# Six sets of expert weight buffers instead of four in a two-layer RWKV, attention and expert trunk

### Which function is being tuned?

```python
def forward(h):
    for i in range(2):
        mix = rwkv7_time_mix(h) if i == 0 else swa_sink_attention(h)
        h = layer_norm(ALPHA * h + mix, ln_mix_g[i], ln_mix_b[i])
        scores = sigmoid(h @ router)                    # 64 experts, group-limited top 8
        gate = scores[idx] / sum(scores[idx]) * 2.5
        routed = sum(gate * ((silu(h[tok] @ w_gate[e]) * (h[tok] @ w_up[e])) @ w_down[e]))
        shared = (silu(h @ sh_gate) * (h @ sh_up)) @ sh_down
        h = layer_norm(ALPHA * h + shared + routed, ln_ffn_g[i], ln_ffn_b[i])
    return h[16:]
```

### Which lines change?

There are 18 slots in six sets. The six ring slots, nine in the arena, and three more in the arena, of which two (15 and 16) first hold the shared gate and up weights. `ORDER` says which slots make up the sets. Expert loads are put into SyncE's order within the end of RWKV (eleven, then two and two) and within attention (six, then five and four); each waits for what last used its slot. The last three wait for the shared expert's up product. Residual sums are formed in `h` itself and not in an extra buffer. The scatter buffers are two instead of four. The second half of the shared gate and up products runs before expert 0 except for the last quarter, which follows it, and the shared down product runs within experts 1 to 3. The loop's body holds 12 experts instead of 8, with 8 ahead of it and 8 behind it.

```diff
-UNROLL = 8
-HEAD = 5
-TAIL = 3
-SETS = 4
+UNROLL = 12
+HEAD = 8
+TAIL = 8
+SETS = 6
+FIXED = 3 * SETS
+ORDER = (2, 3, 6, 7, 8, 9, 10, 11, 12, 13, 14, 4, 5, 0, 1, 15, 16, 17)
...
         def plan_experts(l):
-            for s in range(RING, 3 * SETS):
-                slot_free[s] = (rv if l == 0 else av).end()
+            if l == 0:
+                for slot in range(RING, 15):
+                    slot_free[slot] = rv.at(f"y_{NCH - 1}")
+            else:
+                for slot in range(RING, 12):
+                    slot_free[slot] = end_dve[0].end()
+                for slot in (12, 13):
+                    slot_free[slot] = av.at("add4")
+                slot_free[14] = av.at(f"add{LAST}")
+            for slot in (15, 16, 17):
+                slot_free[slot] = moe_pe[l].at("su1")
...
-        ysc = [view(8736 + 1024 * b, D, rows=SLOTS) for b in range(4)]
+        ysc = [view(6272 + 1024 * b, D, rows=SLOTS) for b in range(2)]
...
+        slots = [ring[:, i, :] for i in range(RING)] + [view(8704 + SLOT * i, SLOT) for i in range(5)] \
+            + [view(21760 + SLOT * i, SLOT) for i in range(4)] + [view(SLOT * i, SLOT) for i in range(3)]
+        shared_w = [slots[15], slots[16], lnrow[:, :, :].rearrange("p a b -> p (a b)")]
...
+        def mm_shared_down(pe, l, u):
+
+            r0, n = TILES[u // 2]
+            if u >= 2:
+                pe.wait_ge(*moe_dve[l].at("sd", u - 2))
+            for j in range(2):
+                m = nc.tensor.matmul(ps[0:n, bS[u % 2], :], shm[:, j, r0:r0 + n],
+                                     shared_w[2][:, D * j + 512 * (u % 2):][:, 0:512], start=(j == 0), stop=(j == 1))
+            m.then_inc(*moe_pe[l].step("sd", u))
...
-            keep_busy(SPARE_BANK[1], 4)
+            pe.wait_ge(*moe_act[l].at("sg0"))
+            mm_shared(pe, l, "sg1", range(KC))
+            pe.wait_ge(*moe_dve[l].at("sm0"))
+            mm_shared(pe, l, "su1", range(KC // 2))
             pe_turn_x(pe, L, l, (0, 0))
 
             def body(e):
                 pe_expert(pe, L, l, e)
                 if early(e, 0):
-                    pe.wait_ge(*moe_act[l].at("sg0"))
-                if early(e, 2):
-                    pe.wait_ge(*moe_dve[l].at("sm0"))
-                if isinstance(e[0], int) and e[1] < 4:
-                    mm_shared(pe, l, ("sg1", "su1")[e[1] // 2], range(KC // 2 * (e[1] % 2), KC // 2 * (e[1] % 2) + KC // 2))
+                    mm_shared(pe, l, "su1", range(KC // 2, KC))
+                if early(e, 1):
+                    pe.wait_ge(*moe_dve[l].at("sm1"))
+                    pe.wait_ge(shared_loaded[2], 16 * (l + 1))
+                if isinstance(e[0], int) and 1 <= e[1] <= 3:
+                    for u in (2 * e[1] - 2, 2 * e[1] - 1):
+                        mm_shared_down(pe, l, u)
...
             for l in range(2):
-                sp.wait_ge(*(rp.at(f"y_{NCH - 1}") if l == 0 else av.at(f"neg{LAST}")))
-                for j, w in enumerate((I["shared_w_gate"], I["shared_w_up"])):
-                    sp.dma_start(shared_w[j], w[l].rearrange("(p k) n -> p (k n)", k=KC)).then_inc(shared_loaded[j], 16)
                 set_main(l)
+                if l == 0:
+                    sp_enter(sp, main, l, *range(11))
+                    shared(l, 0, rv.at("res0_2"))
+                    sp_enter(sp, main, l, 11, 12)
+                    shared(l, 1, rp.at("o1_1"))
+                    sp_enter(sp, main, l, 13, 14)
+                else:
+                    static("qkv")
+                    sp.wait_ge(bias_loaded, 16 * 15)
+                    sp_enter(sp, main, l, *range(2, 8))
+                    static("ao")
+                    sp_enter(sp, main, l, 0, 1, 8, 9, 10)
+                    shared(l, 0, ap.at(f"sc{LAST}"))
+                    shared(l, 1, ap.at(f"pv{LAST}"))
+                    sp_enter(sp, main, l, 11, 12, 13, 14)
+                sp_enter(sp, main, l, 15, 16, 17)
                 sp_experts(sp, main, l)
...
-                for u in range(6):
-                    r0, n = TILES[u // 2]
-                    for j in range(2):
-                        m = mm_(ps[0:n, SD_BANKS[u], :], shm[:, j, r0:r0 + n],
-                                shared_w[2][:, D * j + 512 * (u % 2):][:, 0:512], start=(j == 0), stop=(j == 1))
-                    m.then_inc(*st.step("sd", u))
```

More of the change, by code:

```diff
@@ L165, in view @@
             return v
+        headrow = view(31000, D)
+        headones, up16, up16d, low16 = (view(32024 + P * i, P) for i in range(4))
+        blocks = view(32536, 6, BLOCK)
+        notfirst = view(32920, T)
+        headcol = view(33192, 2 * (KC - 1) + 2 * HEADS)
+        headnorm = view(33238, QUARTER)
         routed = [nc.dram_tensor(f"routed{l}", (T * TOPK, D), F32, kind="Internal").ap() for l in range(2)]
@@ L193, in hybrid_trunk @@
         route_consts = sem("route_consts")
-        slot_loaded = [sem(f"slot_loaded{s}") for s in range(3 * SETS)]
+        slot_loaded = [sem(f"slot_loaded{s}") for s in range(FIXED)]
         def chunk_ids(t):
@@ L410, in hybrid_trunk @@
             down, y_a, y_v = sem("down_done"), sem("y_scaled_act"), sem("y_scaled_dve")
-            scattered = [sem(f"scattered{b}") for b in range(4)]
+            scattered = [sem(f"scattered{b}") for b in range(2)]
             base, slot_base, entry_free = 0, None, None
@@ L432, in plan_experts @@
         def plan_experts(l):
-            for s in range(RING, 3 * SETS):
-                slot_free[s] = (rv if l == 0 else av).end()
+            if l == 0:
[9 more added lines that the diff above has]
+                slot_free[slot] = moe_pe[l].at("su1")
             main_slots.append((list(slot_count), list(slot_free)))
             done = (l + 1) * E
-            for s in range(3 * SETS):
-                slot_count[s] += 16 * (E // SETS)
-                slot_free[s] = (main.down if s % 3 == 2 else main.gu, done)
+            for i, slot in enumerate(ORDER):
+                slot_count[slot] += 16 * len(range(i // 3, E, SETS))
+                slot_free[slot] = (main.down if i % 3 == 2 else main.gu, done)
         plan_experts(0)
-        n = 0
-        for q in (4, 5, 0, 1, 2, 3):
-            plan("attn", f"qkv{q}", n % RING, [(slot3(n % RING), w_split(I["attn_w_qkv"][0], 256 * q, 256))],
+        for q, slot in zip((4, 5, 0, 1, 2, 3), (2, 3, 4, 5, 0, 1)):
+            plan("qkv", f"qkv{q}", slot, [(slot3(slot), w_split(I["attn_w_qkv"][0], 256 * q, 256))],
                  ap.at("qa") if q == 0 else ap.at("qb", 2 * q - 1) if q < 4 else ap.at("kvf"))
[L446 to L450, removed]
+        for q, slot in zip(range(4), (4, 5, 0, 1)):
+            plan("ao", f"ao{q}", slot, [(slot3(slot), w_nat(I["attn_w_o"][0], 256 * q, 256))],
+                 ap.at("o0_0" if q < 2 else "o0_1"))
         plan_experts(1)
@@ L500, in hybrid_trunk @@
               view(UX + 1344, KC, T), A[2]]
-        few_o = [view(UX, D, rows=META), view(25440, D, rows=META)]
+        few_o = [view(0, D, rows=META), view(32390, D, rows=META)]
         par = small[:, 0:56]
@@ L614, in hybrid_trunk @@
         scattered_count = nc.sync.alloc_register("scattered_count")
[L616 to L625, removed]
@@ L637, in hybrid_trunk @@
[L637 to L650, removed]
@@ L666, in hybrid_trunk @@
[L666 to L688, removed]
+        mhT = view(4096, KC, T)
+        xs = [view(18944 + 512 * b, 4 * P) for b in range(4)]
+        stage = [view(18944, D), view(19968, D), view(6272, D)]
@@ new lines, in hybrid_trunk @@
+        hot = [view(20992 + 384 * b, NT, 2 * SLOTS) for b in range(2)]
+        ysc = [view(6272 + 1024 * b, D, rows=SLOTS) for b in range(2)]
+        hidT = [view(8320 + 128 * b, 2, SLOTS) for b in range(2)]
+        silu = view(8576, 2, SLOTS)
+        xgT = view(29952, KC, SLOTS)
+        guc = view(30464, 2 * P)
+        values = view(30720, NT, E * 3)
+        posm = view(31296, NT, E)
+        iota_s = view(31488, 2, 2 * SLOTS)
+        sidx = [view(31744 + b, 1, rows=SLOTS, dt=I32) for b in range(INDICES)]
@@ new lines, in hybrid_trunk @@
+        gate_s = [view(31756 + b, 1) for b in range(INDICES)]
+        gidx = [view(31768 + b, 1, dt=I32) for b in range(INDICES)]
+        row_at = view(31780, 1)
+        shm = view(31784, 2, T)
+        shid = view(32328, 2, T)
+        score = view(32872, NT, E)
+        choice = view(33064, NT, E)
+        gsc = view(33256, NT, GROUPS)
+        grank = view(33280, NT, GROUPS)
+        top8 = view(33304, NT, 8)
+        gsum = view(33328, NT)
+        grec = view(33331, NT)
+        most = view(33334, 1)
@@ new lines, in hybrid_trunk @@
+        tokid = view(33335, NT)
+        dest8 = view(33338, NT)
+        tok2 = view(33341, NT)
+        tie = view(33344, GROUPS, GROUPS)
+        sel = view(33408, NT, E)
+        tie2i = view(33600, 4 * SLOTS + NT, dt=I32)
+        top2 = view(7296, NT, GROUPS * 8)
+        cmp1 = view(7488, NT, GROUPS, GROUPS)
+        cmp2 = view(7680, NT, GROUPS, GROUPS)
```

(100 more changed lines are left out.)

115 lines of the change are left out of this document (40 added, 75 removed).

### What did one profiled run look like?

How to read it: one execution, slowest core, us unless ns; L and a number is a source line. 1 busy time by engine, 2 the same in 40 slices (tenths; PEclk the granted TensorE clock), 3 DMA queues, 4 the chain that set the end, 5 groups by cost and what they waited for, 6 DMA issues and landing times.

```text
span 1651.4 us, 33659 instructions
## 1 busy us (share of the span) xinstructions
PE 1462.9 (89%) x12824; PEld 950.6 (58%) x12824; DVE 615.8 (37%) x1580; ACT 318.4 (19%) x743; POOL 330.2 (20%) x412
## 2 busy tenths in 40 slices
PE   6989988899998888888888798999998888888886
PEld 4776877656665555555554376566655555555542
DVE  5362352672333333333332704533333333333327
ACT  1521332111111111111111015201111111111110
POOL 6012000021222222222221200212222222222210
PEclk9999989899999999999999799989999999999998
DMA  6330002359999999999997961399999999999986
GB/s 199 125 113 1 4 4 80 105 202 383 409 414 414 415 416 415 416 415 414 415 416 307 357 181 52 116 377 397 414 415 415 415 415 415 416 415 416 415 347 246
DMA packets 139862, 508.21 MB, mean 308 GB/s; under 512 B 29273, under 2 KB 58273, under 8 KB 104188
## 3 DMA queue, kind: packets, MB, share of 16 engines
q1 hardware_dynamic: 103312, 456.49, 69.2%
q0 software_dynamic: 22288, 41.89, 7.1%
q10 hardware_dynamic: 14172, 8.54, 1.8%
HBM read 501.38 MB, written 36.90 MB: 326 GB/s over the span
## 4 chain that ended last, share of the span: by engine, by line
PE 42%; SPq 23%; DMA 23%; DVE 6%; issue 3%; POOL 1%; ACT 1%; ACTq 0%; DVEq 0%; POOLq 0%
SPq L844 23%; DMA arena<-in_moe_w_up 21%; PE ps L781 10%; PE ps L1423 6%; PE ps L799 3%; PE ps L1553 3%; PE ps L1865 2%; PE ps L1967 2%; PE ps L762 1%; PE ps L769 1%; DMA arena<-routed 1%; PE ps L1748 1%; PE ps L1006 1%; PE ps L1849 1%; PE ps L1760 1%
## 5 line engine op out<-in xcount | busy, mean ns | idle before, releaser
L781 PE MATMUL ps<-arena 128*64 128x256 f32 x2048 | 234.6, 381 | 57.0 <-DMA arena<-in_moe_w_up 57.0
L781 PE MATMUL ps<-ring,arena 128*64 128x256 f32 x2048 | 234.6, 382 | 51.7 <-DMA ring<-in_moe_w_up 37.7
L774 DVE COPY arena<-ps 128x512 f32<-128x512 f32 x128 | 88.6, 692 | 512.3 <-PE ps L769 512.3
L781 PEld LDWEIGHTS ps<-arena 128*64 128x64 f32 x2048 | 163.6, 137 | 151.1 <-issue 106.2
L818 POOL DMA_INDIRECT arena<-hrows,arena x128 | 129.4, 1011 | 584.2 <-DVE arena L814 570.3
L781 PEld LDWEIGHTS ps<-ring,arena 128*64 128x64 f32 x2048 | 154.6, 137 | 153.5 <-issue 78.7
L823 POOL DMA_INDIRECT routed<-arena x128 | 117.9, 921 | 240.3 <-DVE arena L942 175.9
L942 DVE TENSOR_SCALAR arena<-ps,arena 64x512 f32<-64x512 f32 x128 | 95.1, 743 | 162.2 <-PE ps L799 162.2
L896 ACT COPY arena<-ps 128x256 f32<-128x256 f32 x128 | 47.6, 372 | 536.7 <-PE ps L781 536.7
L906 ACT ACTIVATE arena<-ps,arena 64x512 f32<-64x512 f32 x128 | 87.5, 683 | 206.0 <-PE ps L799 206.0
L799 PE MATMUL ps<-ring,arena 128*64 128x512 f32 x512 | 124.0, 605 | 0.0
(11 more groups left out here) (375 smaller groups left out, 1577.4 us busy)
## 6 DMA issues: line engine op xcount, KB each, us to landing
ring<-in_moe_w_gate SPq DMA_DIRECT2D x64, 1024.0 KB, 24.4
ring<-in_moe_w_up SPq DMA_DIRECT2D x64, 1024.0 KB, 24.7
ring<-in_moe_w_down SPq DMA_DIRECT2D x64, 1024.0 KB, 24.1
arena<-in_moe_w_gate SPq DMA_DIRECT2D x64, 1024.0 KB, 24.8
arena<-in_moe_w_up SPq DMA_DIRECT2D x64, 1024.0 KB, 24.3
arena<-in_moe_w_down SPq DMA_DIRECT2D x64, 1024.0 KB, 23.8
arena<-routed SPq DMA_DIRECT2D x16, 1024.0 KB, 14.5
ring<-in_attn_w_qkv SPq DMA_DIRECT2D x6, 1024.0 KB, 16.1
```

What stands on the lines that cost most here:

```text
L774: return nc.vector.tensor_copy(xgT.rearrange("p (r j) m -> p j r m", r=2), ps[:, bU, :].rearrange("p (j r m) -> p j r m", j=4, r=2))
L781: mm = nc.tensor.matmul(dst[SLOTS * j:SLOTS * j + SLOTS, 0:FF], xgT[:, k, :], slot_of(s + j)[:, FF * k:FF * k + FF], start=(k == 0), stop= ...
```

### What were the times without the change?

| what | us |
|---|---|
| median of 3 runs | 1659.56 (1654.01 to 1660.28) |
| profiled execution, its own time | 1653.13 |
| its span in the trace | 1651.4 |
| TensorE busy | 1462.9 (89%) |
| VectorE, GpSimd, ScalarE busy | 615.8, 330.2, 318.4 |
| layer 0: shared gate and up loads issued | 304.45, 304.83 |
| layer 0: the first eleven expert loads issued | 349.13 to 358.28 |
| layer 0: first and last gate and up product | 382.14, 888.13 |
| layer 1: the first eleven expert loads issued | 1059.65 to 1067.18 |
| layer 1: first and last gate and up product | 1094.55, 1600.02 |

### What did the forecast say?

The prediction took weight loads, not TensorE, as the bound where the change acts. Gains of 8.6 us in each of two layers, 2 at the end and 1 for quieter queues made 20 us: 1639 us, range 1628 to 1651.

### Faster or slower?

New time over old: 0.9894, so faster.

The changed kernel took 1643.0 us (median of 14 runs, 1637.06 to 1656.61), the kernel before 1661.25 us (14 runs, 1654.01 to 1666.98). The ratio is 0.9894, with a 95% interval of 0.9871 to 0.9916: 1.1% faster, about 17.6 us. The profiled executions lie closer, with spans of 1643.8 and 1651.4 us, because RWKV, whose computation is unchanged, took 5.9 us longer in the one taken of the changed kernel (its last projection ends at 355.0 instead of 349.1 us; the granted clock up to 350 us was 0.92 and 0.94; the last projections before it already start 5.9 us later, 320.95 for 315.03). So stages are compared, not positions.

The account below looks back on a forecast made before the run.

Parts of the forecast that it names:

- The bound: Where the change acts, weight loads and not TensorE bind; an expert's loads take 8.3 us, TensorE's work 6.93.
- 8.6 us in the first layer: First layer's experts: queue opens at about 391, 177 loads of 2.76 us end at 879.5, a gain of 8.6 us.
- The shared products: Ahead of expert 0: second half's shared products cost about 6.7 us, three quarters replacing filler, opening the queue at about 391.
- The step that failed: Sixth set, where shared gate and up weights are read: halts the queue until their last product and itself brings nothing.
- the forecast's rule: In each layer's experts, what counts is how many loads remain once TensorE starts to free slots, at 2.76 us each.
- TensorE's faster pace hides the down products: Within experts 1 to 3: shared down products cost TensorE 10.6 us per layer, which its faster pace hides.
- The tail: At the end, the shared down product of 10.62 us leaves the chain; counted as 2 us, none in the first layer.
- The microsecond for quieter queues: Ahead of the second experts, quieter queues were to gain 1 us.
- The rival: Experts wait for scatters with two buffers instead of four: 0.3 us on each of 128, about 1678 us; slower 0.05.

### Why was the prediction right, and where a step of it was not?

**Main cause, as measured.** The forecast was 1639 us, 20 less than before. The kernel took 1643.0 us, 17.6 less by the ratio. The kernel is 1.1% faster because two more sets of slots, filled ahead of the experts while the DMA used to rest, let it move 3.2 MB more by 100 us after the mixing stage's last projection in layer 0, and it then runs at the same 415 GB/s to the layer's end; 3.2 MB are 7.6 us, and the layer took 6.3 us less from that projection to its last expert (539.0 to 532.7), the other layer 6.9 (540.4 to 533.5). With the changed kernel cut back to four sets and all else kept, the time was 1669.2 us, 0.61% above the kernel before; with all six it is 1.06% below. So, with everything else of the change in place, the two sets are worth 1.67%, about 28 us, and that rest without them costs 10. In layer 0 it takes both the sets and the early start: with six sets and the loads begun only after the last projection, that layer took 538.4 us, 0.6 less than before; with the early start, four sets and the shared down products moved to experts 5 to 7, the kernel took what the kernel before took (ratio 0.9996).

**What the rest costs.** The change puts the shared down products into experts 1 to 3. They take 10.7 us each there, while the DMA fills a set in 8.3. With four sets nothing is queued behind, and the busy share of the DMA engines fell to 0.86 and 0.93 for 50 us. When in that four-set kernel the down products alone were moved to experts 5 to 7, the share went to 1.02 and the time from 1669.2 to 1656.2 us (ratios 1.0061 and 0.9996, which is 10.8 us). In the changed kernel the three loads of the sixth set, which are all queued at once when SyncE's queue goes on after its pause, cover that gap: shares of 1.02. With five sets they are missing, and the shares were 0.85 and 0.96.

**What the early start is worth.** Loads held back to the old starting event, with six sets kept, gave 1652.0 us (ratio 0.997 for 0.9894, 12.6 us) and layers 5.7 and 2.7 us longer. In layer 0 the changed kernel is 12.5 MB, or 30 us, ahead of the kernel before when the last projection ends, and loses most of it from 355.9 to 396.4 us, when all slots are taken and SyncE's queue stands still. The Trainium skill advises, in the page "DMA: Bandwidth & Descriptors", section "Rules for kernel authors", to issue a DMA early and wait on its semaphore late, since the fixed setup cost then overlaps. This case agrees with the advice, with 8.4 us in the two layers; what was gained here was bytes moved, and of the 30 us of lead that standstill for want of free slots left 6.3.

**Step by step.**

- The bound. The forecast took the weight loads as the bound, with each layer's end set by the loads left when the queue reopens. Right for the changed kernel: the queue reopened at 396.4 us, 41.4 after the last projection (42 was forecast), and 177 loads then took 491.3 us to the last expert, 2.78 us each (2.76 was forecast; that is 2.8 us more, and less the 0.5 us of the earlier opening it is the 2.3 that were missing from 8.6 us in the first layer).
- The rate. Both kernels hold 414 to 415 GB/s once slots are free. The Trainium skill, in the page "DMA: Bandwidth & Descriptors", section "Bandwidth", has 425 GB/s for 16 MB transfers from HBM issued from GpSimd, with one core at work; the trace is 2.4% below it, with 1 MB loads issued from SyncE and gathers and scatters in its stream.
- The shared products. The second half's gate and up products were forecast to cost the 6.7 us of the first half. They took 7.4 and 2.0 us, 9.4 in all, at a granted clock of 0.93 around them, but three quarters of them replaced filler (products that only keep TensorE at work), and expert 0 began only 1.2 us later after the last projection (34.3 us for 33.0, rounded).
- The step that failed: that the sixth set "itself brings nothing", as it only halts the queue. Without it (and with a longer loop body) the kernel took 1663.0 us and the layers 11.2 and 10.0 us more, where the forecast's rule gave 3.5 less. The forecast looked at when the queue reopens, and not at whether slots then come free fast enough. The same slip made it say that TensorE's faster pace hides the down products. An expert with them takes 10.7 us, more than the DMA's 8.3; the sixth set hides them.
- Luck. That the total came out near the forecast although this wait stood nowhere in its sum is in part luck: the set that was given no worth covered the cost that was called hidden. The count of loads left at the reopening gives the time only as long as the DMA is kept full from there on.
- The consequence of that slip, tested: with the shared up product all ahead of expert 0 the queue opened 6.5 and 5.9 us earlier, which should have given 12.4 us by that rule, and gave 0.9 and 0.7 us a layer and nothing in the whole kernel (1644.6 us, ratio 0.9922). With the down products moved to experts 5 to 7 as well the kernel took 1631.0 us in four runs (ratio 0.9832), 10 less than the changed kernel by the ratios and 9.3 by the two layers of the trace; the intervals of the two ratios still overlap a little.
- The tail. 2 us were forecast for taking the 10.6 us of shared down product off the end, and 2.0 were measured (51.4 to 49.4). The wait moved to the scatters and their read-back, as the chain of the changed kernel shows in its last rows:

```profile
1604.24 2.73 DMA routed<-arena
1607.07 3.44 DMA arena<-routed
1610.64 3.57 PE ps L1852 x4
1614.21 8.15 PE ps L1858 x16
```

- Part of it was given back by the clock. Before, the down products kept TensorE at work up to the sums; now it stands idle for 8 us ahead of them. The granted clock from 1610 to 1620 us is 0.68 for 1.00 before, and 1.00 again in the 10 us after; the four products for the last tokens took 3.57 us where they took 1.89. That is its lower level, 1.2 GHz for 2.4. The page "TensorE: Matmul & The Clock Gate" of the Trainium skill, section "What's actually happening", says that the throttled state is the default and activity releases it; the trace agrees. What a warm TensorE would bring here was not tried.
- The microsecond for quieter queues ahead of the second layer's experts did not come. From the last projection to expert 0 are 35.2 us, as before (35.0), and from the first layer's last expert to that projection 173.2 us for 171.5. The read-back and the products that add the scattered rows end as soon as before (41.3 and 41.2 us after that expert's start). Of the 1.7 us, 0.6 lie in the vector steps right behind them and 1.1 in attention's key and value products, which took 16.91 us for 15.80 with a granted clock of 0.64 for 0.78 over their first 8 us.
- The rival, that two scatter buffers instead of four would hold up experts, did not happen: from 435 us on, as long as loaded sets are in stock, experts follow each other every 6.93 us, the pace of before.

Sum: 6.3 and 6.9 for the layers, 2.0 for the tail, less 1.7 between them, is 13.5 us by the traces, where the ratio gives 17.6 with an interval of 3.7 either way (0.9871 to 0.9916). Twenty were forecast. The residual sums formed in `h` and the loop body of 12 for 8 experts were not tested by themselves.

### What carries over to other kernels?

When a stream of loads bounds a stage, count the bytes that it has moved by a fixed moment early in the stage: here that one number (MB by 100 us after the last projection) gave the order of the changed kernel and its six variants in layer 0 and, for the kernel before and five variants, their distance in time from the changed kernel to within 1.4 us. The five-set variant was 3.4 us slower than it says. An earlier start, an earlier reopening and more buffers each help only where the next limit (free buffers, then the consumer's pace while it does side work) isn't already holding the stream. So side work of the consumer belongs where buffers are full and queued, not in the first rounds after a pause.

### What did the runs show of the hardware that was not expected?

In the kernel with five sets, whose loop body holds 20 experts instead of 12, TensorE stood still in the first layer for 9.9 us with its weights landed. Its chain:

```profile
609.53 25.68 DMA arena<-in_moe_w_up
635.21 9.87 issue
645.08 6.45 PE ps L782 x32
```

"issue" means that the profile shows nothing that it waited for. The product after it ran partly at the lower clock (6.45 us for 3.67; the granted clock from 640 to 650 us was 0.50). In the second layer the trace has 3.8 us of the same kind. Both stand ahead of expert 32, which is the first of the loop's second pass (12 experts ahead of the loop and 20 in it). In that run the instruction queues moved 2.17 MB (1.87 and 0.30) and in the changed kernel 1.50 (1.26 and 0.24), so instructions that come late at the jump back are a likely reason, but this was not tested. The DMA stayed at a share of 1.02 through the pause. Of the 11.2 us that its first layer took longer than the changed kernel's, 7.8 are the 3.2 MB that it was behind after 100 us; the other 3.4 us are left unexplained, with the DMA at 411 GB/s from 430 to 550 us for 413. In the second layer they are 5.7 of 10.0 us.
